# Expert weights read in 16 KB runs, blocks of experts unrolled, and the order of experts computed earlier

**Profile.** One profiled execution on the slowest core, in us unless ns is written; L12 is line 12 of the kernel. 1 busy time (PEld: TensorE's weight loads), 2 busy tenths in 40 slices (PEclk: granted clock), 3 DMA queues, 4 the chain that ended last, 5 costly groups with the idle time before them and its releaser, 6 DMA issues.

```text
span 816.5 us, 10340 instructions
## 1 busy us (share of the span) xinstructions
PE 736.0 (90%) x4203; PEld 452.1 (55%) x4203; DVE 222.9 (27%) x532; ACT 127.4 (16%) x258; POOL 15.2 (2%) x34
## 2 busy tenths in 40 slices
PE   7999999999999999889999999999999987566655
PEld 6869844688889875624434434434434555224322
DVE  3457399262122023641111211111111111101001
ACT  2423001141331210200110101001000011100111
POOL 1112000000000000000000000000000000000000
PEclk9999999999999999999999999999999999969988
DMA  9972243633530972279999999999999999999994
GB/s 314 387 257 94 91 149 107 210 104 108 190 115 24 411 287 103 104 264 407 403 409 409 410 410 409 410 409 410 409 410 410 409 409 408 409 409 409 408 410 156
DMA packets 74214, 246.14 MB, mean 301 GB/s; under 512 B 4109, under 2 KB 6338, under 8 KB 74178
## 3 DMA queue, kind: packets, MB, share of 16 engines
q1 hardware_dynamic: 72094, 245.47, 77.2%
q10 hardware_dynamic: 2084, 0.15, 0.2%
HBM read 244.56 MB, written 1.05 MB: 301 GB/s over the span
## 4 chain that ended last, share of the span: by engine, by line
PE 77%; SPq 14%; DMA 3%; DVE 3%; ACT 2%; issue 1%; POOL 0%; DVEq 0%; POOLq 0%
PE ps L1210 17%; PE ps L1450 16%; SPq L407 13%; PE ps L1465 9%; PE ps L1222 8%; PE ps L1428 5%; PE ps L1476 5%; PE ps L1234 5%; PE ps L1380 3%; DMA ring<-in_w_exp_out_dram 3%; PE ps L1253 2%; PE ps L1170 1%; ACT arena L636 1%; PE ps L1514 1%; PE ps L1527 1%
## 5 line engine op out<-in xcount | busy, mean ns | idle before, releaser
L1210 PE MATMUL ps<-hT,ring 128*128 128x256 f32 x640 | 140.9, 380 | 1.3 <-DVE hT L705 1.3
L1210 PEld LDWEIGHTS ps<-hT,ring 128*128 128x128 f32 x640 | 120.7, 190 | 18.3 <-DVE hT L705 1.6
L1450 PE MATMUL ps<-ring,arena 128*64 128x512 f32 x416 | 91.8, 592 | 0.0
L1222 PE MATMUL ps<-ring,hT 128*128 128x512 f32 x160 | 69.2, 592 | 0.0
L1450 PEld LDWEIGHTS ps<-ring,arena 128*64 128x64 f32 x416 | 35.7, 137 | 53.6 <-issue 53.6
L1514 PE MATMUL ps<-ring,arena 128*32 128x256 f32 x512 | 35.4, 428 | 24.9 <-DMA ring<-in_w_exp_in_dram 24.9
L1465 PE MATMUL ps<-ring,arena 128*64 128x512 f32 x208 | 47.5, 597 | 7.7 <-ACT arena L636 7.7
L1428 PEld LDWEIGHTS ps<-arena 128*128 128x128 f32 x416 | 48.1, 194 | 8.9 <-issue 8.9
L1476 PE MATMUL ps<-arena 128*128 128x512 f32 x104 | 50.4, 629 | 1.0 <-DVE arena L1140 1.0
L1222 PEld LDWEIGHTS ps<-ring,hT 128*128 128x128 f32 x160 | 30.2, 190 | 36.9 <-issue 36.8
L1428 PE MATMUL ps<-arena 128*128 128x128 f32 x416 | 50.4, 280 | 0.0
(11 more groups left out here) (238 smaller groups left out, 579.6 us busy)
## 6 DMA issues: line engine op xcount, KB each, us to landing
ring<-in_w_exp_in_dram SPq DMA_DIRECT2D x42, 2048.0 KB, 14.8
arena<-in_w_exp_in_dram SPq DMA_DIRECT2D x22, 2048.0 KB, 14.3
ring<-in_w_exp_out_dram SPq DMA_DIRECT2D x21, 2048.0 KB, 12.4
ring<-in_w_in_dram SPq DMA_DIRECT2D x14, 2048.0 KB, 10.3
arena<-in_w_exp_out_dram SPq DMA_DIRECT2D x11, 2048.0 KB, 12.7
ring<-in_w_out_dram SPq DMA_DIRECT2D x2, 2048.0 KB, 7.6
ring<-in_w_in_dram SPq DMA_DIRECT2D x2, 1024.0 KB, 7.7
ring<-in_w_conv_o_dram SPq DMA_DIRECT2D x1, 2048.0 KB, 7.4
```

Source lines behind the costliest of these rows:

```text
L1210: last = mm(o[:, c * S2:(c + 1) * S2], w[:, k, c * P:(c + 1) * P], hT[:, k, :], start=k == 0, stop=k == KD - 1)
L1222: last = mm(o[:, a * W:(a + 1) * W], hT[:, k, a * P:(a + 1) * P], w[:, k, :], start=k == 0, stop=k == KD - 1)
L1450: last = mm(ps[f * CAP:(f + 1) * CAP, 6 + j, :].rearrange("p (g n) -> p g n", g=2), xg[:, k, j * CAP:(j + 1) * CAP], expert_cols(g, k, f), ...
```

**Old kernel.**

- median of 3 runs: 816.2 us (815.1 to 819.38)
- profiled execution, its time / its span: 818.31 us / 816.5 us
- TensorE matmul busy: 736.0 us (90%)
- VectorE (DVE) busy: 222.9 us (27%)
- ScalarE (ACT) busy: 127.4 us (16%)
- granted TensorE clock, mean: 0.973
- DMA moved: 246.14 MB, mean 301 GB/s
- DMA packets: 74214, of them 6338 under 2 KB, 74178 under 8 KB

**Task.**

```python
def hierarchical_moe(h, w_coarse, b_coarse, w_fine, b_fine, w_exp_in, w_exp_out):
    '''Top-1 expert group, then top-2 SwiGLU experts inside that group.'''
    ...
    w = jax.nn.softmax(top_logit, axis=-1) * p_top
    expert_id = grp * EXPERTS_PER_GROUP + local
    combine = jnp.sum(jax.nn.one_hot(expert_id, N_EXPERTS, dtype=jnp.float32) * w[..., None], axis=1)
    y = jnp.zeros(t.shape, jnp.float32)
    for e in range(N_EXPERTS):
        gate, up = jnp.split(t @ w_exp_in[e], 2, axis=-1)      # w_exp_in[e]: 1024 x 1024
        y = y + combine[:, e:e + 1] * ((jax.nn.silu(gate) * up) @ w_exp_out[e])   # 512 x 1024
    return y
...
        h = rms_norm(x, ffn_norm_g[l])
        x = x + hierarchical_moe(h, w_coarse[l], b_coarse[l], w_fine[l], b_fine[l], w_exp_in[l], w_exp_out[l])
```

**Patch.**

- The expert matrices are laid over partitions so that one partition reads four neighbouring rows: one run of 16 KB instead of four of 4 KB. The contraction index is therefore split as (p k) rather than (k p), and everything that feeds it follows: the scaled h2, the ffn gain, the router weights, and the columns of the hidden product. For 64-slot experts TensorE reads those columns in groups of two with gaps of two; for 32-slot experts it reads them contiguously, and the multiply on VectorE changes the order.
- The experts go in blocks listed by width (ten of two 64-slot, three of four 32-slot experts), all unrolled on TensorE, VectorE and ScalarE.
- For 32-slot experts the transpose of the activation is done by VectorE (32 x 32 blocks) and no longer by TensorE and ScalarE.
- The order of experts is computed right after the first block's places; ranks and weights by order follow after the first expert's multiply.

```diff
-    PAIRS, LOW, QUAD = 10, 32, 4
...
+    for shape in [(2, 0)] * 10 + [(0, 4)] * 3:
...
+        BLOCKS.append([(o, w, sum(widths[:i])) for i, (o, w) in enumerate(zip(of, widths))])
...
         def expert_cols(g, k, f):
-            return expert_rows(g, k // CB)[:, k % CB, :].rearrange("p (g f n) -> p g f n", g=2, f=2)[:, :, f, :]
+            return expert_rows(g, k // CB)[:, k % CB, :].rearrange("p (g q f b) -> p g f q b", g=2, f=2, b=2)[:, :, f]
+        def low_cols(g, k, f):
+            return expert_rows(g, k // CB)[:, k % CB, :].rearrange("p (g f n) -> p g f n", g=2, f=QUAD)[:, :, f, :]
...
-                sp.dma_start(expert_rows(g, part), src.rearrange("a (k p) n -> p (a k) n", p=P))\
+                sp.dma_start(expert_rows(g, part), src.rearrange("a (p k) n -> p (a k) n", p=P))\
...
-                expert = sp.value_load(expert_at[n:n + 1, 0:1], min_val=0, max_val=E - 1)
+                expert = sp.value_load(expert_at[ORDER[n]:ORDER[n] + 1, 0:1], min_val=0, max_val=E - 1)
...
+            def scale_rows(to, a, rstd, done, order="x (k p) -> x k p"):
                 for half in range(2):
                     c = slice(half * D // 2, (half + 1) * D // 2)
-                    v.tensor_scalar(to[:, a, c], xs[:, a, c], rstd, None, ALU.mult).then_inc(done, 1)
+                    v.tensor_scalar(to[:, a, c].rearrange("x (k p) -> x k p", p=P), xs[:, a, c].rearrange(order, p=P), rstd,
+                                    None, ALU.mult).then_inc(done, 1)
...
-                scale_rows(h2, a, col(X2_RSTD, a), s_h2)
+                scale_rows(h2, a, col(X2_RSTD, a), s_h2, "x (p k) -> x k p")
...
-            place_group(rank, 0, 2)
+            place_block(0, rank)
+            order_experts()
+            gathered(0)
...
-            weigh_group(0, weight, 0, 2)
-            gathered(0)
-            order_experts()
-            by_order()
+            weigh_block(0, weight)
...
+                n = lows = 0
+                for q, members in enumerate(BLOCKS):
+                    for i, (_, width, at_slot) in enumerate(members):
+                        b, mine = 6 + n % 2, slice(at_slot, at_slot + width)
+                        dve.wait_ge(s_sil, n + 1)
+                        if width == CAP:
+                            v.tensor_tensor(e_act[:, n % 2, :].rearrange("p (b q) -> p q b", b=2),
+                                            e_sil[:, n % 2, :].rearrange("p (q b) -> p q b", b=2),
+                                            bank(b)[:, FH:2 * FH].rearrange("p (q b) -> p q b", b=2), ALU.mult)\
+                                .then_inc(s_act2, 1)
+                        else:
+                            act = e_act[:, n % 2, 0:P]
+                            v.tensor_tensor(act.rearrange("p (k q) -> p q k", k=CB),
+                                            e_sil[:, n % 2, 0:P].rearrange("p (q k) -> p q k", k=CB),
+                                            bank(b)[:, P:2 * P].rearrange("p (q k) -> p q k", k=CB), ALU.mult)\
+                                .then_inc(s_low, 1)
+                            lows += 1
+                            dve.wait_ge(s_low, lows)
+                            v.transpose(e_actT[:, 2 * (n % 2), :], act).then_inc(s_act2, 1)
+                        if i == 0 and q + 1 < len(BLOCKS):
+                            if q == 0:
+                                by_order()
                             dve.wait_ge(s_GwT_ps, q + 1)
...
+                            place_block(q + 1, rank_at)
+                            weigh_block(q + 1, weight_at)
...
                         for f in range(2):
-                            last = mm(ps[f * CAP:(f + 1) * CAP, 6 + j, :].rearrange("p (g n) -> p g n", g=2),
-                                      xg[:, k, j * CAP:(j + 1) * CAP], expert_cols(g, k, f), start=k == 0, stop=k == KD - 1)
+                            last = mm(ps[f * CAP:(f + 1) * CAP, 6 + n % 2, :].rearrange("p (g q b) -> p g q b", g=2, b=2),
+                                      xg[:, k, at_slot:at_slot + CAP], expert_cols(n % GROUPS, k, f),
+                                      start=k == 0, stop=k == KD - 1)
...
+                def low_out(n):
+
+                    pe.wait_ge(s_act2, n + 1)
+                    expert_landed(n // GROUPS, n % GROUPS, (2,))
+                    for f in range(FT):
+                        for c in range(QUAD):
+                            last = mm(ps[c * LOW:(c + 1) * LOW, 6 + n % 2, 256:512],
+                                      e_actT[:, 2 * (n % 2), f * LOW:(f + 1) * LOW],
+                                      expert_rows(n % GROUPS, 2)[:, f, c * 256:(c + 1) * 256], start=f == 0, stop=f == FT - 1)
```

More of the change, by code:

```diff
@@ L60, in hybrid_decoder_layer @@
     FIXED = 3
-    PAIRS, LOW, QUAD = 10, 32, 4
-    FIRST_LOW = 2 * PAIRS
-    QUADS = (E - FIRST_LOW) // QUAD
-    assert (FIRST_LOW - FIXED + 1) * (LOW + 1) > 2 * SEQ
+    LOW, QUAD = 32, 4
+    HIGHS = 20
+    BLOCKS = []
+    n_high, n_low = 0, HIGHS
+    for shape in [(2, 0)] * 10 + [(0, 4)] * 3:
+        widths = [CAP] * shape[0] + [LOW] * shape[1]
+        of = [*range(n_high, n_high + shape[0]), *range(n_low, n_low + shape[1])]
+        n_high, n_low = n_high + shape[0], n_low + shape[1]
+        BLOCKS.append([(o, w, sum(widths[:i])) for i, (o, w) in enumerate(zip(of, widths))])
+    ORDER = [o for b in BLOCKS for o, _, _ in b]
+    assert sorted(ORDER) == list(range(E)) and ORDER[:FIXED] == [*range(FIXED)]
+    assert (HIGHS - FIXED + 1) * (LOW + 1) > 2 * SEQ
     with ExitStack() as ctx:
@@ L115, in hybrid_decoder_layer @@
         tap_rows = at(11, P)
+        ffn_rows = at(11.25, D // 2)[0:2, :]
         idx_s = at(2, P).bitcast(I32)
@@ L157, in col @@
             return st[:, name + i:name + i + n]
-        MIXG, FFNG, BG, CVB, LNG, LNB, LB, HNG, QG, KG = 0, 8, 16, 40, 44, 48, 52, 56, 57, 58
+        MIXG, BG, CVB, LNG, LNB, LB, HNG, QG, KG, FFNG = 0, 8, 32, 36, 40, 44, 48, 49, 50, 51
+        NROW = 51
         NVEC = 59
@@ L243, in hybrid_decoder_layer @@
         s_key = sem("load_keys_ready")
+        s_low = sem("low_products_ready")
         s_in_used = [sem(f"expert_in_part{i}_used") for i in range(2)]
@@ L345, in hybrid_decoder_layer @@
         y_sb = at(18.75, D)
[L346 to L350, removed]
+        SCATTERS = TT + len(BLOCKS) - 1
         NL = G + E
@@ L389, in _ @@
                     sp.dma_start(to[:, :, 0:W // 2], src[:, :, 0:W // 2]).then_inc(s_first, 16)
-                    rows = [(FFNG, ffn_norm_g, 8), (BG, b_gate, 24), (CVB, conv_b, 4),
+                    rows = [(BG, b_gate, 24), (CVB, conv_b, 4),
                             (LNG, conv_ln_g, 4), (LNB, conv_ln_b, 4), (LB, lb_logits, 4), (HNG, hgrn_norm_g, 1)]
@@ L393, in _ @@
                         sp.dma_start(vec_rows[r:r + n, :], v[0].rearrange("(r p) -> r p", p=P)).then_inc(s_small, 16)
+                    sp.dma_start(ffn_rows, ffn_norm_g[0].rearrange("(c r) -> c r", c=2)).then_inc(s_small, 16)
                     for r, v in ((QG, q_norm_g), (KG, k_norm_g)):
@@ L536, in _ @@
             act.dma_start(b_router[0:1, G:G + E], b_fine[0:1, :]).then_inc(s_router_w, 16)
-            act.dma_start(w_router[:, :, 0:G], w_coarse[0].rearrange("(k p) n -> p k n", p=P)).then_inc(s_router_w, 16)
-            act.dma_start(w_router[:, :, G:G + E], w_fine[0].rearrange("(k p) n -> p k n", p=P)).then_inc(s_router_w, 16)
+            for half in range(2):
+                d = slice(half * D // 2, (half + 1) * D // 2)
+                k = slice(half * CB, (half + 1) * CB)
+                act.dma_start(w_router[:, k, 0:G], w_coarse[0, d, :].rearrange("(p k) n -> p k n", p=P))\
+                    .then_inc(s_router_w, 16)
+                act.dma_start(w_router[:, k, G:G + E], w_fine[0, d, :].rearrange("(p k) n -> p k n", p=P))\
+                    .then_inc(s_router_w, 16)
             act.wait_ge(s_hms, 1)
@@ L627, in _ @@
             with act.If(n_most <= CAP):
[L628 to L632, removed]
+                n = highs = 0
+                for q, members in enumerate(BLOCKS):
+                    for i, (_, width, at_slot) in enumerate(members):
+                        b, mine = 6 + n % 2, slice(at_slot, at_slot + width)
+                        cols = FH if width == CAP else P
+                        act.wait_ge(s_in_used[1], n + 1)
+                        nc.scalar.activation(e_sil[:, n % 2, 0:cols], bank(b)[:, 0:cols], ACT.Silu).then_inc(s_sil, 1)
+                        if i == 0:
@@ L633, in _ @@
                             act.wait_ge(s_GwT_ps, q + 1)
                             nc.scalar.activation(wplaceT, bank(4)[:, 0:S2], ACT.Copy).then_inc(s_GwT, 1)
[L635 to L655, removed]
+                        if width == CAP:
+                            act.wait_ge(s_T_ps, highs + 1)
+                            highs += 1
+                            nc.scalar.activation(e_actT[:, 2 * (n % 2):2 * (n % 2) + 2, :],
```

(223 more changed lines are left out.)

1 line of the change is left out of this document (removed).

**Forecast.** TensorE was to bound the 64-slot experts and DMA the later loads. Expert 19 ending at 647.4 and 28 loads at 4.88 us put the last landing at 784, not 803.4; with 0.5 us added, 19 us saved: 797 us, range 791 to 812.

**Effect.** The edit saved 0.61% of the run time.

The changed kernel takes 811.41 us (median of 6 runs, 810.15 to 813.33) against 816.42 us for the kernel before beside it: a ratio of 0.9939, 95% interval 0.992 to 0.9957. It is faster by 0.6%, a quarter of the 2.4% that were forecast (797 us); it lies inside the forecast range of 791 to 812 us, at its slow end. The profiled execution has a span of 809.1 us against 816.5.

A forecast was written before the change was run, and what follows sets the result against it.

The forecast's parts named there:

- Longer runs give bandwidth: Expert loads: 16 KB runs at an estimated 610 ns give 429 GB/s, 4.88 us a load and 14.65 us an expert, from 15.35.
- long runs without bandwidth: Expert loads: if the longer runs bring no bandwidth, only the earlier start is left, about 813 us; no chance given.
- TensorE takes over the 64-slot part: 64-slot experts: loads at 14.65 us fall below TensorE's unchanged 15.14 us an expert, so TensorE alone paces; expert 19 ends at 647.4.
- a slower read in pairs with gaps: Hidden product's 32 matmuls: 5% slower is 0.34 us an expert; 25% adds 34 us, about 832 us; slower kernel 0.07.
- 28 loads left at 4.88 us behind expert 19: From expert 19's end, the last load of expert 22 and all of 23 to 31 take 137 us, landing at 784, not 803.4.
- Earlier order and first multiply: Start of the experts: ranking no longer precedes the first multiply, removing 2.9 us of idle TensorE; the earlier order itself buys little.
- VectorE's side: Reordering multiply covered by scatter or gather, strided scaling of h2 adds 0.5 us, DVE transposes lie in a DMA-bound stretch.

**Why the prediction was right in direction and wrong in size.**

**Main cause.** The kernel got faster because runs of 16 KB let the loads move at 425 to 429 GB/s instead of 409 behind the first 20 experts, where the queue of loads stays full. It got only 0.6% faster, and not 2.4%, for two reasons. In the first 20 experts TensorE, not DMA, now sets the pace, and the same change slowed TensorE there by 0.34 us an expert. And the loads behind expert 19 took 6.9 us longer than forecast, above all because an earlier load was still unfinished there. With the hidden product's weights read in one contiguous stretch again, all else as changed, the last load landed at 791.50 us instead of 796.27 and the kernel took 0.9855 of the time before, where the whole change took 0.9939; 7.4 us of the 12.2 by which the last load missed its forecast were still there.

**Longer runs give bandwidth: right.** The forecast took the fixed cost of a run from the rates of 2 KB and 4 KB runs and gave 429 GB/s for 16 KB. In the 32-slot part 425 to 429 was measured. The long runs alone, put into the kernel before, gave 0.9872; the changed kernel with 4 KB runs gave 0.9981. The measured 811.4 us lies next to the 813 that the forecast had for long runs without bandwidth, but that is chance: the bandwidth came, and other terms took it back. The Trainium skill ("DMA: Bandwidth & Descriptors", "Measured") has 425 GB/s for a 16 MB load on another issue path; the rate here agrees with it.

**TensorE takes over the 64-slot part: right, but its pace was wrong.** The forecast kept TensorE at 15.14 us an expert. It named a slower read in pairs with gaps only as the way to a slower kernel, with 0.34 us an expert at 5%, and left that out of the sum: a term put at nothing. That slowdown is what happened: 32 matmuls took 7.20 us instead of 6.87 (+4.8%), and only these changed, so an expert took 15.48 us. They took 7.20 us with 4 KB loads too, so it is the read and not the loading; no run tells the gap from the finer pattern of the access. Over 20 experts that is 6.8 us. Expert 19, the last with 64 slots, ended at 652.76 us, 5.4 later than the forecast 647.4; the contiguous read brought it to 646.21. The Trainium skill ("SBUF — State Buffer", "Door 1: The DMA port swizzle") says that at least two hits on a 16-byte line are needed for full bandwidth, and that each access that crosses to a new line pays a penalty. A pair of float32 with a gap of two hits each line twice, but goes to a new line twice as often as a contiguous read; the trace shows a cost of 4.8%, so two hits alone did not give the contiguous speed here.

**28 loads left at 4.88 us behind expert 19: mis-sized.** The forecast counted 28 loads from the end of expert 19 (those that need a buffer which expert 19 or a later one frees), each at its pure transfer time, as if every earlier one had landed. They took 143.5 us, not 136.7. The first of the 28 was issued at 652.93 and landed 9.7 us later, not 4.88: the load before it, issued at 644.7, landed 12.2 us later, at 656.9, which is 4 us after that issue. The other 27 took 133.7 us, 4.95 each. Of the 6.9 us that were missed, 4.8 are that first landing and 2.1 the rest, mostly the rate. The kernel before showed this already: there the same stretch took 153.1 us (650.31 to 803.44), which is 29.9 loads of its 5.12 us and not 28. The two errors together, 5.4 and 6.9, are the 12.2 us between the forecast landing of the last load at 784.1 and the measured 796.27. Even with TensorE's additions narrowed, where the loads ran at 426 to 427 GB/s from 380 us to 780, the last load landed at 785.70, 1.6 us behind that forecast. The forecast time was missed by 14.4 us (797 against 811.4). The other 2.2 us are mostly no step of the forecast: it took its 19 us from the median of 816.2, while the profiled execution that it read took 818.31.

**Why the loads are slower than 427 GB/s at TensorE's pace.** 6.29 MB every 15.48 us are 406 GB/s, and 405 to 407 was measured. The rest is a gap once an expert: behind the issue of an output matrix the rate falls for some 4 us (328 and 377 GB/s, then 428 again). With TensorE's additions cut from 3.63 to 0.99 us a pair, the loads moved 427 GB/s over the whole 64-slot part and the kernel took 0.9764. That shows the pacing. That the dips are the time a newly issued load needs until it moves at full rate fits the windows, but no run took it apart.

**Earlier order and first multiply: nearly right at the start, small at the end.** The forecast took 2.9 us off, because the ranking no longer stands ahead of the first multiply. TensorE's wait for that multiply fell from 2.87 to 0.74 us, and the transpose behind it began 2.6 us sooner. Of two kernels with long runs and contiguous reads, the one with the earlier order, the unrolled blocks and the transposes on VectorE ended expert 19 2.7 us sooner (646.21 against 648.91), but its last load landed only 0.9 us sooner, as the loads themselves had little slack (416 and 414 GB/s). Their ratios, 0.9855 and 0.9872, can't be told apart within their intervals.

**VectorE's side: right, and smaller than forecast.** The forecast took the reordering multiply as covered and 0.5 us for the strided scaling ahead of the router. The multiply went from 0.42 to 0.61 us and the scaling of one half row block from 0.48 to 0.68. The first is covered by TensorE's other work from the second expert on; behind the second, the router's result was 0.45 us later (340.32 us against 339.87), of which 0.23 stood already ahead of the scaling (330.91 against 330.68), so it cost about 0.2. The transposes of the 32-slot experts on VectorE lie where the loads are the limit, as forecast; no run took them alone.

**What to carry to other kernels.**

A layout that makes loads cheaper makes some reader pay: price that reader before the change and put the price into the sum, above all when the gain on the loads hands the bottleneck to that very engine. Where two resources are within 2% of each other (15.35 against 15.14 us an expert here), a gain on one is capped by the other, and a loss of 2% on the other comes through for the most part (of 6.6 us at expert 19, 4.8 at the last load here). And when counting the loads left at the moment the bottleneck changes, take the measured time from issue to landing for the first of them, not the pure transfer time, and try the count on the kernel before: there it gave 28 loads where the trace had the time of 29.9.

**What the runs showed of the hardware.**

- Float32 matmuls of 512 columns whose moving operand is read in pairs with gaps of two elements took 7.20 us for 32, against 6.87 where each half was one contiguous stretch of 256.
- Contiguous runs of 2, 4 and 16 KB a partition moved at 387, 409 to 410 and 426 to 429 GB/s from HBM with the queue full.
- A "DMA share" of 0.99 does not tell a full queue: at 0.99 the rate was 405 GB/s and at 1.01 it was 427, with the same packets. The rate and the time from issue to landing tell it.
- VectorE multiplied 128x256 float32 in 610 ns when it read contiguously and wrote every second result into the other half of the tile, and in 421 ns with a contiguous write.
